# Splitting the index choice of a sparse-attention layer over three engines, and projecting two query tiles one block earlier

### What is the reference?

```python
def _index_select(qi, wi, ki, pos_q, k_sel):
    dots = jnp.einsum('bqhd,bkd->bqhk', qi, ki).astype(jnp.float32) * IDX_DIM ** -0.5
    score = jnp.einsum('bqh,bqhk->bqk', wi.astype(jnp.float32) * IDX_HEADS ** -0.5, jax.nn.relu(dots))
    admissible = jnp.arange(ki.shape[1])[None, :] <= pos_q[:, None]
    _, idx = lax.top_k(jnp.where(admissible, score, -jnp.inf), k_sel)
    return idx, idx <= pos_q[None, :, None]
...
def _odd_prompt(h, op, table):
    norm, w_in, w_out = op
    qc, kc, vc, gc, qi, ki, wi = _odd_project(_rmsnorm(h, norm), w_in)
...
def _odd_sample(h, cache_k, cache_v, cache_i, page_table, li, op, table):
    ki_all = jnp.concatenate([cache_i[li, page_table].reshape(b, past, IDX_DIM).astype(ki.dtype), ki], axis=1)
    idx, _ = _index_select(qi, wi, ki_all, pos_q, min(TOPK_MAX, (past + t) // 4))
...
```

### What does the change do?

- Queries: the unit programs are shared by both blocks. Six of the 24 units (two query tiles) are made in the index block, the first before any index product, the others in halves between chunks; 18 remain in the choice block.
- Index block: products go in chunks of 512 columns through three slots of banks. Tile 8 (16 prompt rows) is no longer added up by VectorE: one product over all heads and one product with the weights replace it. The weights reach partitions through a small DRAM tensor instead of eight scattered transfers. Pages are fetched by SyncE and GpSimd alone, 80 of the 128 with numbers read into registers in the block before. The wait for the index outputs moves to the end of the block.
- Choice block: the 31 steps are unrolled. GpSimd compares the last rows with the candidate in two pieces and ScalarE counts the hits; VectorE counts the other six arrays. The token products take their rows straight from `actT` through a ring of six banks, and the last tile's three groups go to different column groups of the array.

```diff
                 for k in range(2):
-                    load_pair(sp, io["w_in_o"][0], 2 * P * k, m.ring[:, k], m.pf1_in[k])
+                    load_pair(sp, io["w_in_o"][0], 2 * P * QUERY_PAIRS[k], m.ring[:, k], m.pf1_in[k])
+                m.early_sp = index_pages(sp, m, io, INDEX_SP[:EARLY_PAGES])
...
                 m.n_out += 3
-                sp.wait_ge(m.s_out, 16 * m.n_out)
...
+                m.early_pool = index_pages(pool, m, io, INDEX_POOL[:EARLY_PAGES])
...
+INDEX_ALL = [(p, q, j) for p in range(NB // 2) for q in range(2) for j in range(N_PAGES)]
+INDEX_SP, INDEX_POOL = INDEX_ALL[0::2], INDEX_ALL[1::2]
+EARLY_PAGES = 40
+def index_pages(eng, m, io, which):
+    return [eng.value_load(m.pages[0:1, (2 * p + q) * N_PAGES + j:(2 * p + q) * N_PAGES + j + 1], min_val=0,
+                           max_val=io["cache_c_idx"].shape[0] - 1) for p, q, j in which]
...
+    NS = len(SLICES)
+    product, copied = m.sem("qu_product"), m.sem("qu_copied")
+    w = io["w_in_o"][0]
+    def place(u):
+        return u // (2 * NS), 2 * QUERY_PAIRS[u // (2 * NS)] + u % (2 * NS) // NS, SLICES[u % NS]
+    def load(sp, n):
+        sp.wait_ge(product, 2 * NS * (n - 1))
+        load_pair(sp, w, 2 * P * QUERY_PAIRS[n], m.ring[:, n % 2], m.pf1_in[n % 2])
+    def make(pe, u, bank, half=None):
+        n, f, (t0, tn) = place(u)
+        if u % (2 * NS) == 0 and half != 1:
+            pe.wait_ge(m.pf1_in[n % 2], 16 * (n // 2 + 1))
+        for c in range(KC) if half is None else range(KC // 2 * half, KC // 2 * half + KC // 2):
+            last = nc.tensor.matmul(m.ps[:, bank, 0:tn], m.ring[:, n % 2, c, f % 2 * P:f % 2 * P + P],
+                                    m.actT[:, c, t0:t0 + tn], start=(c == 0), stop=(c == KC - 1))
+        if half != 0:
+            last.then_inc(product, 1)
+    def copy(act, u, bank):
+        n, f, (t0, tn) = place(u)
+        act.wait_ge(product, u + 1)
+        nc.scalar.activation(m.qT[:, f, t0:t0 + tn], m.ps[:, bank, 0:tn], ACT.Copy, scale=float(P) ** -0.5)\
+            .then_inc(copied, 1)
+    return load, make, copy, copied
+QUERY_PAIRS = (3, 0, 1, 2)
+EARLY_UNITS = 6
...
+        chunks = [(n, c, min(c + 512, t * P + P)) for n, (t, a) in enumerate(pairs) for c in range(0, t * P + P, 512)]
+        last_chunk = {n: j for j, (n, _, _) in enumerate(chunks)}
+        halves = {3 * k + 2: k for k in range(2, 2 * EARLY_UNITS)}
+        TAIL_SUM = 3 * 2 * EARLY_UNITS
+        assert TAIL_SUM < len(chunks)
+        tail_parts = [(c, min(512, L - c)) for c in range(0, L, 512)]
+        tail_out = lambda k: m.ps[32 * (k // 2):32 * (k // 2) + TAIL, UNIT_BANK + k % 2, 0:tail_parts[k][1]]
+        sample_sum = (5, 0, 1, 2, 3)
...
+        def load_pages(eng, which, early, sem):
+            for k, (p, q, j) in enumerate(which):
+                at = early[k] if k < len(early) else index_pages(eng, m, io, which[k:k + 1])[0]
+                eng.dma_start(pages[64 * q:64 * q + 64, p, j, :],
+                              ci[bass.ds(at, 1), :, :].rearrange("o d t -> d (o t)")).then_inc(sem, 16)
...
-                sp.wait_ge(s["zeroed"], 1)
                 with nc.allow_non_contiguous_dma(reason="indexer weights onto partitions"):
-                    for b in range(NB):
-                        sp.dma_start(wcol[RB * b:RB * b + HI, :], w[TAIL + b:TAIL + b + 1, FULL, :])\
+                    for k in range(RB // HI):
+                        sp.dma_start(m.w_rows[0].rearrange("(b k h) -> k b h", k=RB // HI, h=HI)[k], w[TAIL:LAST, FULL, :])\
+                            .then_inc(s["weights_out"], 16)
+                    for x in range(2):
+                        sp.dma_start(m.w_rows[1].rearrange("(x a r) -> x r a", x=2, r=TAIL)[x],
+                                     w[0:TAIL, FULL, x:HI:2])\
+                            .then_inc(s["weights_out"], 16)
+                load_pages(sp, INDEX_SP[:EARLY_PAGES], m.early_sp, s["pages_sp"])
...
-                                                    m.kiT[rows, c:c1], start=True, stop=True)
+                make_unit(pe, 0, UNIT_BANK)
+                pe.wait_ge(s["qt_out"], 1)
+                for k, (c, n) in enumerate(tail_parts):
+                    last = nc.tensor.matmul(m.ps[:, TAIL_AT + k, 0:n], qt[:], m.kiT[:, c:c + n], start=True, stop=True)
+                last.then_inc(s["dots_t"], 1)
+                pe.wait_ge(s["swap_in"], 16)
+                nc.tensor.matmul(m.ps[:, UNIT_BANK + 1, 0:4 * NB].rearrange("p (a b) -> p a b", b=NB), swap[:],
+                                 m.qiT[:, :, L:T], start=True, stop=True).then_inc(s["swapped"], 1)
+                for j, (n, c, c1) in enumerate(chunks):
+                    t, a = pairs[n]
+                    if j == 1:
+                        pe.wait_ge(s["relued_t"], 1)
+                    if j >= SLOTS:
+                        pe.wait_ge(s["relued"], 2 * (j - SLOTS + 1))
+                    for parity in range(2):
+                        rows = slice(64 * parity, 64 * parity + 64)
+                        last = nc.tensor.matmul(m.ps[:, 2 * (j % SLOTS) + parity, 0:c1 - c],
+                                                m.qiT[rows, a, t * P:t * P + P], m.kiT[rows, c:c1], start=True, stop=True)
                     last.then_inc(s["dots"], 1)
-                pe.wait_ge(s["pages_sp"], 16 * 2 * PAIRS * len(SP_PAGES))
-                pe.wait_ge(s["pages_act"], 16 * 2 * PAIRS * len(ACT_PAGES))
-                pe.wait_ge(s["pages_pool"], 16 * 2 * PAIRS * len(POOL_PAGES))
-                pe.wait_ge(s["relued"], 2 * len(pairs))
+                    if j in halves:
+                        u, half = halves[j] // 2, halves[j] % 2
+                        if u == 1:
+                            pe.wait_ge(s["qs_out"], 1)
+                        else:
+                            pe.wait_ge(unit_copied, u - 1)
+                        make_unit(pe, u, UNIT_BANK + u % 2, half)
+                    if j == TAIL_SUM:
+                        pe.wait_ge(unit_copied, EARLY_UNITS)
+                        pe.wait_ge(s["wz_out"], 1)
+                        for k, (c, n) in enumerate(tail_parts):
+                            last = nc.tensor.matmul(tail_out(k), wzt[:], relu_t[:, c:c + n], start=True, stop=True)
+                        last.then_inc(s["summed_t"], 1)
+                pe.wait_ge(s["pages_sp"], 16 * len(INDEX_SP))
+                pe.wait_ge(s["pages_pool"], 16 * len(INDEX_POOL))
+                pe.wait_ge(s["relued"], 2 * len(chunks))
                 for j in range(4):
                     for p in range(PAIRS):
                         last = nc.tensor.matmul(m.ps[COLS * p:COLS * p + COLS, j, :], qs[:, p, :],
...
                                                 start=True, stop=True)
                     last.then_inc(s["dots_s"], 1)
...
+                act.wait_ge(s["dots_t"], 1)
+                src = m.ps[:, TAIL_AT:TAIL_AT + len(tail_parts), :].rearrange("p a b -> p (a b)")[:, 0:L]
+                nc.scalar.activation(relu_t[:], src, ACT.Relu, scale=64 ** -0.5).then_inc(s["relued_t"], 1)
+                copy_unit(act, 0, UNIT_BANK)
...
+                def tail():
+                    dve.wait_ge(s["summed_t"], 1)
+                    for k, (c, n) in enumerate(tail_parts):
+                        dst = m.chosen[FULL][:, c:c + n]
+                        if k < 2:
+                            V.tensor_copy(dst, tail_out(k))
+                        else:
+                            V.tensor_tensor(dst, tail_out(k), causal[0:TAIL, 0:TAIL], ALU.add)
...
+    load_unit, make_unit, copy_unit, copied = units
+    groups = GATE_COLS + KV_COLS
+    NG = len(groups)
+    UNITS, RING = H * len(SLICES), 6
+    TOKENS = UNITS + NG * FULL
+    ALL = TOKENS + NG
+    bank = lambda i: i % RING
     with ExitStack() as own:
...
+        pieces = [(0, 512 * 2), (512 * 2, w_last)]
+        half_count = sb("half_count", [r_last, len(pieces)])
...
-            with dve.Fori(0, BITS) as i:
...
+        UNIT_US, TOKEN_US, LOOP_US, LOOP_AT = 4.8, 7.1, 7.8, 26.0
+        at = lambda i: (i - EARLY_UNITS + 1) * UNIT_US if i < UNITS else \
+            (UNITS - EARLY_UNITS) * UNIT_US + (i - UNITS + 1) * TOKEN_US
+        order = sorted([(at(i), "out", i) for i in range(EARLY_UNITS, TOKENS)]
+                       + [(LOOP_AT + LOOP_US * i, "count", i) for i in range(BITS)])
...
+            def _(pool):
+                for i in range(BITS):
+                    pool.wait_ge(s["cand_out"], i + 1)
+                    for a, b in pieces:
+                        nc.gpsimd.tensor_scalar(hits_last[:, a:b], x_last[0:r_last, a:b],
+                                                cand[0:r_last, LAST_J:LAST_J + 1].bitcast(F32), None, ALU.is_ge)\
+                            .then_inc(s["hits_out"], 1)
+            @block.tensor
+            def _(pe):
+                def free(i):
+                    if i >= EARLY_UNITS + RING:
+                        pe.wait_ge(copied, i - RING + 1)
```

(141 more changed lines are left out.)

187 lines of the change are left out of this document (82 added, 105 removed).

### What does the profiler show before the change?

The page is one execution under the profiler, slowest core; times in us unless marked ns, Lnnn a source line. Parts: engine busy times, 40 slices in busy tenths (PEclk is TensorE's granted clock), DMA queues, the critical chain, the costliest instruction groups (busy, mean ns, idle before and its releaser), DMA issues. The chain is left out here.

```text
span 2396.4 us, 30482 instructions
## 1 busy us (share of the span) xinstructions
PE 2130.4 (89%) x9806; PEld 1287.1 (54%) x9806; DVE 1100.6 (46%) x2447; ACT 675.1 (28%) x1559; POOL 270.0 (11%) x357
## 2 busy tenths in 40 slices
PE   6999899999788886889699999967999997898997
PEld 4555466655677774556443544622654435675443
DVE  1100000363656655899413122057988886752122
ACT  3221000131333344667400121034111116663110
POOL 1000000000323321211111121030000000001311
PEclk9999999998899996999889899979999997998999
DMA  8010112010000002210254555021300002103855
GB/s 271 37 53 18 56 35 70 13 38 1 5 10 10 8 8 76 79 40 10 102 147 148 169 175 183 6 60 64 113 0 26 26 19 73 63 10 130 281 171 170
DMA packets 127349, 178.39 MB, mean 74 GB/s; under 512 B 23176, under 2 KB 96712, under 8 KB 125792
## 3 DMA queue, kind: packets, MB, share of 16 engines
q1 hardware_dynamic: 94536, 129.55, 16.4%
q0 software_dynamic: 10256, 25.10, 3.3%
q10 hardware_dynamic: 22416, 22.00, 3.1%
HBM read 147.07 MB, written 29.61 MB: 74 GB/s over the span
## 5 line engine op out<-in xcount | busy, mean ns | idle before, releaser
L595 PE MATMUL banks<-actT 128*128 128x350 f32 (+1 forms) x960 | 283.8, 459 | 8.0 <-ACTq L605 8.0
L595 PEld LDWEIGHTS banks<-actT 128*128 128x128 f32 x960 | 182.9, 191 | 108.0 <-ACTq L605 8.1
L214 PE MATMUL banks<-fr_w,actT 128*128 128x512 f32 (+1 forms) x640 | 226.6, 516 | 0.6 <-DMA fr_w<-w_in_e_dram 0.6
L522 PE MATMUL banks<-ptg_w,heads 128*128 128x512 f32 (+1 forms) x432 | 185.8, 592 | 1.7 <-ACT heads L469 1.7
L3550 DVE TENSOR_SCALAR_CACHE_REDUCE ch_hits<-c_chosen,ch_cand 128x384 bf16<-128x384 f32 (+1 forms) x186 | 175.9, 946 | 21.2 <-DVE ch_cand L3555 15.4
L214 PEld LDWEIGHTS banks<-fr_w,actT 128*128 128x128 f32 x640 | 123.8, 195 | 102.5 <-issue 93.3
L2520 PE MATMUL banks<-a_weights,actT 128*128 128x512 f32 x384 | 175.5, 606 | 0.0
L522 PEld LDWEIGHTS banks<-ptg_w,heads 128*128 128x128 f32 (+1 forms) x432 | 77.7, 180 | 109.3 <-issue 109.3
L2520 PEld LDWEIGHTS banks<-a_weights,actT 128*128 128x128 f32 x384 | 71.2, 192 | 96.6 <-issue 96.5
L1871 ACT ACTIVATE aa_prob<-aa_prob,aa_mx 128x128 f32<-128x128 f32 (+7 forms) x128 | 98.1, 767 | 82.7 <-DVE aa_mx L1969 68.4
L660 PE MATMUL banks<-actT,kv_rows 128*128 128x350 f32 (+1 forms) x384 | 120.5, 474 | 1.0 <-PEq L388 1.0
(11 more groups left out here) (526 smaller groups left out, 3429.3 us busy)
## 6 DMA issues: line engine op xcount, KB each, us to landing
tok_rows<-fr_stage SPq DMA_DIRECT2D x8, 1028.0 KB, 3.9
fr_w<-w_in_e_dram SPq DMA_DIRECT2D x8, 1024.0 KB, 19.8
a_pages<-cache_a_k_dram SPq DMA_DIRECT2D x58, 128.0 KB, 2.9
c_pages<-cache_c_k_dram SPq DMA_DIRECT2D x54, 128.0 KB, 3.9
c_pages<-cache_c_k_dram POOLq DMA_DIRECT2D x49, 128.0 KB, 4.1
actT<-w_in_e_dram SPq DMA_DIRECT2D x6, 1024.0 KB, 5.5
a_weights<-w_out_e_dram SPq DMA_DIRECT2D x3, 2048.0 KB, 12.8
a_pages<-cache_a_v_dram SPq DMA_DIRECT2D x48, 128.0 KB, 3.3
```

Source lines behind the costliest of these rows:

```text
L214: last = nc.tensor.matmul(m.ps[:, j, 0:w_j.shape[-1]], m.actT[:, c, t * P:t * P + P], w_j[:, c, :], start=(c == 0), stop=(c == KC - 1))
L522: last = nc.tensor.matmul(m.ps[0:r, j, 0:g[1]], rows[:, slot, c, 0:r], weights[j][:, c, :], start=(c == 0), stop=(c == KC - 1))
L595: last = nc.tensor.matmul(m.ps[:, NS * j + k, 0:tn], wring[:, s, c, j * P:(j + 1) * P], m.actT[:, c, t0:t0 + tn], start=(c == 0), stop=(c ...
```

### What were the times without the change?

| | before |
|---|---|
| time, median of 3 (lowest to highest) | 2402.07 us (2396.41 to 2405.69) |
| profiled execution, its own time | 2398.09 us |
| its span | 2396.4 us |
| mean granted TensorE clock | 0.944 |
| busy TensorE / VectorE / ScalarE / GpSimd | 89% / 46% / 28% / 11% |

### Faster or slower?

The kernel now needs 2.4% less time.

The changed kernel took 2341.49 us (median of 4, 2339.18 to 2346.56) against 2401.24 for the kernel before: ratio 0.9761, 95% interval 0.9743 to 0.9779. The profiled execution took 2342.18 us with a span of 2340.5; that is 55.9 us less than the span before.

The account below looks back on a forecast made before the run. The prediction took VectorE's search to end the old choice block and TensorE the new one, with idle TensorE time in the index block; 48 + 9 = 57 us off 2402 gave 2345 us, range 2325 to 2380.

Parts of the forecast that it names:

- 48 us in the choice block: Choice block: TensorE sets the end at 265 to 270 us instead of 316.7, which removes about 48 us.
- 9 us in the index block: Index block: moved work fills idle time and the block becomes about 9 us shorter.
- 0.4 us a step: Choice block search: loop gap taken off the 9.73 us step, about 0.4 us.
- a step takes 7.2 us: Choice block search: VectorE's six counts and small operations, about 7.2 us; GpSimd and ScalarE narrowly hidden at about 5.8 us.
- GpSimd's pass over 1024 columns: Choice block, last rows: one GpSimd pass over 1024 elements taken as 2.02 us, two per step.
- GpSimd might be slowed by its neighbour: Choice block: a GpSimd pass over 4 us, from memory access shared with VectorE's counts, makes a step over 10.2 us.
- TensorE would set the choice block's end: Choice block: 18 units (86 us), 24 token products (164), last tile (about 8), turning keys (6): 265 to 270 us.
- about 240 forecast: Choice block: with a start of 14 us the search would take about 240 us.
- moved units fill idle time: Index block: unit 0 and the last rows' products stand in TensorE's 12.45 us wait; moved work fills idle time.
- The term of 72 us for the new pair loop: Index block pair loop: without last rows, with five units (24 us) and two short sums, TensorE needs about 72 us.
- The wait for stores at the index block's head: Index block's head: the wait for stores goes, 3 us.
- the slower course that the prediction names: Choice block: slow GpSimd passes make the search outlast the old one, about 2415 us; slower was given 0.05.

### Why was the prediction right, and which of its terms were wrong?

The prediction gave 2345 us (2325 to 2380) as the sum of 48 us in the choice block and 9 us in the index block. Measured were 2341.49 us; by the traces 39.9 and 14.3 us, and 1.4 at the head of the index block. The forecast of 9 us counted the head in, so the choice block's term was 8 us too large and the index block's 6.7 too small. That the total came out is partly luck: the two misses cancelled.

The main cause of the gain is that in each block the serial chain that set its end lost work and gaps: VectorE's search in the choice block (39.9 us), and turns between TensorE and ScalarE for the last prompt rows in the index block.

- **Unrolling the search, about 20 us.** With VectorE counting all seven arrays but the 31 steps unrolled, a step took 9.06 us instead of 9.73 and the block 296.8 us instead of 316.7. The prediction credited 0.4 us a step for it; it is 0.67, since the small operations with register-picked columns start earlier as well.
- **The last rows on GpSimd and ScalarE, 20 us.** The step falls further, to 8.03 us, and the block to 276.8. The 30 steps alone would give 31 us; 3.6 go at the search's start and 7 behind its end.
- **The last prompt rows off the index block's chain, 19.6 us.** With them left out of the kernel before, that block falls from 97.4 to 77.8 us. The changed kernel replaces them by two short sets of products, and gives 8.6 us back for five query units that it makes there: 11.0 of the block's 14.3 us.

What the last prompt rows cost stands in the timeline of the kernel before:

```profile
1639.79 1.93 PE L3388 MATMUL banks<-heads 64*16 64x512 f32 x12 [2.04 <-ACT ix_relu L3426]
...
1647.74 2.73 PE L3388 MATMUL banks<-heads 64*16 64x512 f32 x12 [2.04 <-ACT ix_relu L3426]
...
1652.52 3.42 PE L3388 MATMUL banks<-heads 64*16 64x512 f32 x12 [2.04 <-ACT ix_relu L3426]
1655.98 1.94 ACT L3426 ACTIVATE ix_relu<-banks 16x1040 f32<-16x1040 f32 x2 [3.52 <-PE banks L3388]
1657.04 2.68 DVE L3481 SCALAR_TENSOR_TENSOR c_chosen_last<-ix_relu,heads,c_chosen_last 16x1040 f32<-16x1040 f32 x2 [2.78 <-ACT ix_relu L3426]
```

TensorE waits 2.04 us for the ReLUs before each pair, ScalarE waits for the products, and VectorE waits for ScalarE (2.78 us): not VectorE's additions but the turns between the other two set the pace here. The same 12 records took 1.93, 1.94, 2.73 and 3.42 us, as the granted clock fell from 1.00 to 0.56 while TensorE was busy about half the time, and the sample products behind them 5.34 us at 0.68 instead of 3.64 at 1.00. By these rows some 4 of the 19.6 us are the clock (an estimate: 2.3 in the last two pairs, 1.7 in the sample products).

Step by step:

- That a step takes 7.2 us, with GpSimd's and ScalarE's part (5.8 us) hidden behind VectorE's six counts, missed. The term mis-sized was GpSimd's pass over 1024 columns: 2.02 us was taken from a product of two tensors on 128 partitions; the comparison took 2.84, or 2.83 with VectorE idle. Two passes (5.72), ScalarE's count (1.06) with its read of 0.19 and the hand-overs come to 7.1 us against 5.9 of VectorE's counts, so VectorE waits 1.2 us in each step. With GpSimd's second piece left out the step was 6.85 us, somewhat below the 7.2 that was forecast: only then is that part hidden. The trace before also had 16 GpSimd products of two tensors over 1024 columns at a mean of 2.82 us; a single fast row was no bound.
- The thought that GpSimd might be slowed by its neighbour was right in kind but not here. Four comparisons with VectorE idle took 11.61 us, 2.9 each with the hand-over, as in the search. Only the first two, beside VectorE's multiplications, were slowed, to 6.66 us from 5.72. The Trainium skill, Advanced Engine Details and Errata, section VectorE Performance Modes, says that GpSimd instructions and VectorE instructions in a two-port mode interfere with or block each other; the trace agrees for the one place where VectorE multiplies plain float32 rows by their sign (below). Beside the counts nothing is slowed; they run at about half the multiplications' rate (2.35 us against 1.28 for the 40 x 2056 elements), and which mode either runs in no run shows. The Trainium skill, GPSIMD Engine Reference, section 4.1, calls one-input operations on GpSimd roughly line-rate; here 1024 columns took it 2.84 us and VectorE 1.28 with the count included, and the measurement decides.
- That TensorE would set the choice block's end, at 265 to 270 us, missed for the changed kernel: the search ended 268.2 us behind the block's start (about 240 forecast), and 8.6 us more came behind that. Most of the 28 us are the 0.8 us a step; the rest is the start, where the sign multiplications took 2.0 us more beside GpSimd, and where in the first two steps VectorE waited 3.8 and 2.6 us for ScalarE, whose counts stand behind copies of query units in its program. The sum of TensorE's work was good: the last tile's products ended at 256.6 us (258 forecast), among them the three column groups, 48 records in 7.06 us (8 forecast). The Trainium skill, TensorE: Matmul & The Clock Gate, Part 3, measured 2.38 times for three column tiles; here 48 records, 20.5 us of work one after another, took 7.06 us, 2.9 times, somewhat better. With one GpSimd piece less TensorE did set the end, at 264.5 us.
- A tail was overlooked. In ScalarE's program the copies of the last token tile stood behind the last bit's counts, so TensorE idled 12.35 us and turned the keys after the search. With those copies one place earlier the block was 6.1 us shorter (270.7 us); the kernel's median (2341.77 us) did not show it within its spread.
- That moved units fill idle time was half right. The first unit fills the wait at the index block's head and costs nothing (8.7 us to the first pair product, 8.8 before). Putting the five others back shortened the index block by 8.6 us and lengthened the choice block by 11.1: a move of 24 us of TensorE work is worth 2.5 us by these lengths, because in the changed index block TensorE is busy 76 of 83 us.
- The term of 72 us for the new pair loop was 6 us too long, and it is the mis-sized term of the index block's forecast: the loop took 66.2 (first pair product at 1577.6, sample products at 1643.8). The sum took the old loop's 43 us of products on full tiles at face value; in the changed kernel the same products are busy for 33.3 us, at a granted clock of 1.00 against a mean of 0.82. In the first 20 us of the old loop it was 0.59, near the lower of TensorE's two levels (1.2 and 2.4 GHz), behind the 12.45 us wait: 2.08 us for four records of 512 columns, and 1.13 once TensorE was kept busy. For the head of the old loop that clock was worth nothing: with nine extra products in the wait the block stayed at 97.9 us, as TensorE only waited longer for ScalarE's ReLU. In the changed loop TensorE is busy 59.8 of 66.2 us, so shorter products should count there; no run tested it.
- The wait for stores at the index block's head was priced at 3 us; the gap there shrank by 1.4. In the slower course that the prediction names, 31 steps of 10.2 us and a start of 14 are 330 us, 13 more than the old block, and with the index block's 9 off the time would be near 2407 us, not 2415.

The other 3.3 us of the index block's 14.3 no run took apart: the bank slots, the chunks, the weight and page transfers and the last rows' own products are in it together. It was not tried to add the units alone to the kernel before.

### What carries over to other kernels?

Price a helper engine by a row of the same operation with the same number of inputs, and take the slowest row of its kind as the bound; then follow the whole chain, hand-overs included, against the work that it should hide behind. Before naming the engine that a stretch hangs on, look which one waits for which: in the old index block TensorE and ScalarE took turns, and VectorE, whose additions come last, ended up waiting for them. A loop of short dependent operations pays for its turn and its register-picked operands (0.67 us a step here). Removing that may be worth as much as moving work to two other engines. When an engine's program interleaves two jobs in a fixed order, look at what stands behind the last wait: the end of the block may hang on copies that were ready long before.

### What did the runs show of the hardware?

- GpSimd beside VectorE. The first two comparisons, in the changed kernel:

```profile
1662.94 5.73 DVE L3734 TENSOR_SCALAR c_chosen<-c_chosen,c_sign 128x384 f32<-128x384 f32 x6
...
1662.96 6.66 POOL L3648 TENSOR_SCALAR ch_hits_last<-c_chosen_last,ch_cand 40x1024 f32<-40x1024 f32 x2 [42.39 <-DVEq L3736]
```

  They took 6.66 us beside VectorE's multiplications of float32 rows in place, against 5.72 beside its counts. The six multiplications took 5.73 us, and 3.70 in the kernel whose GpSimd takes no part:

```profile
1669.37 3.70 DVE L3730 TENSOR_SCALAR c_chosen<-c_chosen,c_sign 128x384 f32<-128x384 f32 x6
```

  So both engines lose there, and neither beside the counts: the comparison takes 2.83 us with VectorE idle and at its fastest in the search, and a count of 1024 columns 1.28 us in every kernel.
- The turn of a register loop on VectorE is not a constant. The same loop took 9.73 us a step in the kernel before and 9.59 when the last prompt rows were left out of the block ahead of it; why is open.
- TensorE's clock also fell while TensorE and ScalarE took short turns. In the kernel before, the granted clock fell from 1.00 (first pair of the last rows) to 0.56 (fourth), with TensorE busy 1.93 of about 4 us in the first turns.
- TensorE's clock after a wait. Turning the keys took 4.32 us behind 12.35 us of idle time, 4.32 behind 4.86 us in the run with the last tile's copies moved, 4.05 behind 12.35 us in the run with four more comparisons, and 2.45 us behind 1.89 us. The stretches of the two, in the changed kernel and in the one with five units put back, show the granted clock in the last column but two, 0.50 and 1.00 (1.2 and 2.4 GHz):

```profile
1920.90:1925.30 4.40, 4.32 (x18) 3.49 (x18) 0.00 (x0) 0.01 (x1) 0.00 (x0) 0.50 0.10 22
```

```profile
1925.20:1927.70 2.50, 2.45 (x18) 1.98 (x18) 0.00 (x0) 0.00 (x0) 0.00 (x0) 1.00 0.18 39
```
